# A two-part network on one core: the last tap of the causal convolutions on ScalarE, the gate function in place, two of three up-projection units and six z units by seven products, and several steps reordered

## What was changed

- Convolutions: the tap that is not shifted, with the bias, is computed by ScalarE (`last_tap`), straight from the bank for plain units, and from the combined tile for seven-product units; VectorE adds the other taps (`more_taps`). The convolved tile has three buffers, and the gate function writes in place.
- `SEVENS`: 12 of the 22 units per feed-forward layer, two of three; `Z_SEVENS`: six of the eight units of the z projection.
- Entering the second block: SyncE fetches the second weight unit only once x2 is complete, VectorE makes the squares, all row sums come after the first tile, and the wait for the small LRU weights stands at their first use. ScalarE tells of the last group's outputs in four steps.
- Entering the scan: the first rows are spread ahead of the barrier, the first two clamps come first, and ScalarE loads the exponential ahead of the barrier. The first step of undoing a norm's scale moves into the convolution loop.

```diff
-SEVENS = range(3, FT - 2, 2)
+SEVENS = [j for j in range(3, FT - 2) if j % 3 != 2]
...
+Z_SEVENS = 6
...
                 sp.wait_ge(sem(name), count)
+                if j == 1:
+                    sp.wait_ge(sem("x2_ready"), KT)
                 fill(TAIL0 + j, *tail[j])
...
                     act.activation(ym[:, k, META:], xT[:, k, :], ACT.Copy, scale=fin_g[:, k:k + 1]).then_inc(sem("ug_ready"), 1)
-                    act.activation(sqb[:, k, META:], xT[:, k, :], ACT.Square, scale=fin_w[:, k:k + 1]).then_inc(sem("squares"), 1)
                 at.h += KT
...
                         act.wait_ge(sem("ffn_conv"), at.ffn + j - 1)
+                    if j >= 3:
+                        act.wait_ge(sem("ffn_act"), at.ffn + j - 2)
                     if j in SEVENS:
...
                             o, free = tile_out(act, at, c == 1)
-                            act.activation(up[:, j % 2, c, 2 + a:], o[:, a:L], ACT.Copy).then_inc(free, 1)
+                            act.activation(up[:, j % 2, c, 2 + a:], o[:, a:L], ACT.Copy)
+                            last_tap(n, j, c, o[:, a2:L], a2).then_inc(free, 1)
                     if j >= 1:
                         ffn_gelu(j - 1, a2)
+                    if j in SEVENS:
+                        act.wait_ge(sem("seven_read"), at.seven)
+                        last_tap(n, j, 0, up[:, j % 2, 0, 2 + a2:], a2)
+                        last_tap(n, j, 1, up[:, j % 2, 1, 2 + a2:], a2).then_inc(sem("tap_ready"), 1)
                 ffn_gelu(FT - 1, a2)
...
+            def last_tap(n, j, c, src, a):
+                i = 2 * j + c
+                return act.activation(cv[:, j % 3, c, a:], src, ACT.Identity, scale=prm(f"f{n}_cw", 2 * 44 + i),
+                                      bias=prm(f"f{n}_cb", i))
             def ffn_gelu(j, a):
                 act.wait_ge(sem("ffn_conv"), at.ffn + j + 1)
...
+                act.activation(cv[:, j % 3, 0, a:], cv[:, j % 3, 0, a:], ACT.Gelu_apprx_tanh).then_inc(sem("ffn_gelu"), 1)
...
-            for n in range(2, ST):
+            for n in range(2, 4):
...
+            def z_silu(n):
+                for c in (n, n + 1):
+                    act.activation(zs[:, c, LATE:], zs[:, c, LATE:], ACT.Silu)
+            for i in range(Z_SEVENS):
+                first_of(zs[:, 4 + 2 * i, LATE:], LATE)
+                if i >= 1:
+                    act.wait_ge(sem("seven_read"), at.seven - 1)
+                    z_silu(2 + 2 * i)
+            act.wait_ge(sem("seven_read"), at.seven)
+            z_silu(2 + 2 * Z_SEVENS)
...
                     act.wait_ge(sem("ssm_conv"), n - 3)
-                act.activation(xp[:, n % 4, 3:], o[:, 0:L], ACT.Copy).then_inc(free, 1)
+                act.activation(xp[:, n % 4, 3:], o[:, 0:L], ACT.Copy)
+                if n >= 4:
+                    act.wait_ge(sem("ssm_silu"), n - 3)
+                act.activation(xv[:, n % 4, :], o[:, 0:L], ACT.Identity, scale=prm("ssm_cw", 3 * CT + n),
+                               bias=prm("ssm_cb", n)).then_inc(free, 1)
                 if n >= 2:
...
             conv_silu(CT - 1)
-            phase(act, 5)
+            arrive(act)
+            act.activation(lamc[:, 7:8], cst("eps"), ACT.Exp)
+            act.wait_ge(sem("phase"), 4 * 5)
...
                                          in1=xT[:, k, :], op0=ALU.mult, op1=ALU.add).then_inc(sem("x2_ready"), 1)
+            for k in range(KT):
+                dve.wait_ge(sem("x2_ready"), k + 1)
+                dve.scalar_tensor_tensor(out=sqb[:, k, META:], in0=xT[:, k, :], scalar=fin_w2[:, k:k + 1], in1=xT[:, k, :],
+                                         op0=ALU.mult, op1=ALU.mult).then_inc(sem("squares"), 1)
...
+            def more_taps(dst, src, w, taps, last, a=0):
+                for k in range(taps):
+                    ins = dve.scalar_tensor_tensor(out=dst, in0=src[:, a + k:k + L], scalar=w(k), in1=dst,
+                                                   op0=ALU.mult, op1=ALU.add)
+                    if k < taps - 1 or last is None:
+                        chain(ins)
+                    else:
+                        ins.then_inc(last, 1)
...
+                def tile_conv(j, c):
+                    i = 2 * j + c
+                    dst, src = cv[:, j % 3, c, a2:], up[:, j % 2, c, :]
+                    if j == 0:
+                        chain(dve.tensor_scalar(dst, src[:, a2 + 2:2 + L], prm(f"f{n}_cw", 2 * 44 + i), prm(f"f{n}_cb", i),
+                                                ALU.mult, ALU.add))
+                    more_taps(dst, src, lambda k: prm(f"f{n}_cw", k * 44 + i), 2, sem("ffn_conv") if c == 1 else None, a2)
...
-                    for c in range(2):
-                        if j == 0:
-                            dve.wait_ge(sem(f"bank_read{(at0 + c) % NL}"), (at0 + c) // NL + 1)
-                        elif j not in SEVENS:
-                            o, free = tile_out(dve, at, c == 1)
-                            dve.wait_ge(free, (at.out + 1) // NL)
-                        elif c == 0:
-                            seven_tiles(j % 2, a)
-                        i = 2 * j + c
-                        conv(cv[:, j % 2, c, a2:], up[:, j % 2, c, :], lambda k: prm(f"f{n}_cw", k * 44 + i),
-                             prm(f"f{n}_cb", i), 3, sem("ffn_conv") if c == 1 else None, a2)
-                    if j >= 1:
+                    if j in SEVENS:
+                        seven_tiles(j % 2, a)
...
+                        if j + 3 in SEVENS:
+                            weight_sums(first_unit[f"w_up{n}"] + j + 3, wsum)
+                        at.taps += 1
+                        dve.wait_ge(sem("tap_ready"), at.taps)
+                        tile_conv(j, 0)
+                        tile_conv(j, 1)
+                    else:
+                        for c in range(2):
+                            if j == 0:
+                                dve.wait_ge(sem(f"bank_read{(at0 + c) % NL}"), (at0 + c) // NL + 1)
+                            else:
+                                o, free = tile_out(dve, at, c == 1)
+                                dve.wait_ge(free, (at.out + 1) // NL)
+                            tile_conv(j, c)
+                        if j >= 1:
+                            gated(j - 1)
+                        if j + 3 in SEVENS:
+                            weight_sums(first_unit[f"w_up{n}"] + j + 3, wsum)
...
-                    if j + 3 in SEVENS:
-                        weight_sums(first_unit[f"w_up{n}"] + j + 3)
...
-            at.ub += KT
+            unit_halves(LATE, zhalf)
+            z_unit = first_unit["w_l1"] + 2
+            weight_sums(z_unit, zsum)
+            weight_sums(z_unit + 1, zsum)
...
+            for n in range(2, 4):
+                tile_skip(at, n % 2 == 1)
+            for i in range(Z_SEVENS):
+                n = 4 + 2 * i
+                seven_into(zs[:, n:n + 2, LATE:], zs_at + n * L + LATE, L, LATE)
+                if i + 2 < Z_SEVENS:
+                    weight_sums(z_unit + i + 2, zsum)
...
-            post_inverse(0)
-            for k in range(KT):
-                restore(k, 0)
...
-            for n in range(2, ST):
-                tile_skip(at, n % 2 == 1)
...
-                conv(xv[:, n % 4, :], xp[:, n % 4, :], lambda k: prm("ssm_cw", k * CT + n), prm("ssm_cb", n), 4,
-                     sem("ssm_conv"))
+                more_taps(xv[:, n % 4, :], xp[:, n % 4, :], lambda k: prm("ssm_cw", k * CT + n), 3, sem("ssm_conv"))
+                if n == 0:
+                    post_inverse(0)
+                elif n <= KT:
+                    restore(n - 1, 0)
...
-            dve.wait_ge(sem("ssm_cb"), 1)
...
+            ssm_clamp(0)
+            ssm_clamp(1)
+            dve.wait_ge(sem("ssm_cb"), 1)
...
+                    if q == QUADS - 1 and o % 2 == 0:
+                        pe.wait_ge(sem("ys_ready"), GROUPS + o // 2)
...
                     if c == 0:
-                        row_sum(KT - 2)
-                        row_sum(KT - 1)
+                        for k in range(KT - 2 if at.post else 0, KT):
+                            row_sum(k)
                 at.unit += 1
...
-            project(pe, at, ST // 2 - 1, lambda k: ub[:, k, LATE:], L, a=LATE)
+            project(pe, at, 1, lambda k: ub[:, k, LATE:], L, a=LATE)
+            at.halves += 1
+            pe.wait_ge(sem("dt_step"), 2)
+            project_seven(pe, at, Z_SEVENS, LATE, zsum, zhalf)
...
+            pe.wait_ge(sem("seven_read"), at.seven - 1)
...
+            pe.wait_ge(sem("dt_step"), 8)
+            ssm_rows((0, 1))
+            for b in range(NL):
+                pe.wait_ge(sem(f"bank_read{b}"), at.out // NL)
+            ssm_rows((2, 3))
+            stay_busy(5, 4)
+            phase(pe, 5)
+            for g in range(SG):
+                mm = pe.matmul(bank[0:META, 5, g * META:(g + 1) * META], xb[:, ST + g, T:L], xb[:, ST + SG + g, T:L],
+                               start=True, stop=True)
```

(17 more changed lines are left out.)

## The computation

```python
def second_block(...):                      # L = 16 meta tokens + 256 tokens, D_MODEL = 1024
    h = concatenate([meta, x])
    for i in range(2):                      # mixer 0: griffin_swa_mixer, mixer 1: mamba2_mixer
        h = h + rms_norm(mixer(rms_norm(h, pre), *mix), post)
        h = h + rms_norm(conv_ffn(rms_norm(h, f_pre), w_up, c_w, c_b, w_down), f_post)
    return h[:, N_META:]

def conv_ffn(u, w_up, conv_w, conv_b, w_down):          # D_FF_2 = 2816, 3 taps
    h = causal_dwconv(u @ w_up, conv_w, conv_b)
    g, up = jnp.split(h, 2, axis=-1)
    return (jax.nn.gelu(g, approximate=True) * up) @ w_down

def mamba2_mixer(u, w_in, conv_w, conv_b, dt_bias, a_log, d_skip, gate_norm, w_out):
    proj = u @ w_in
    z, xbc, dt = jnp.split(proj, [D_SSM, D_SSM + SSD_CONV_DIM], axis=-1)   # 2048, 4096, 32
    xbc = jax.nn.silu(causal_dwconv(xbc, conv_w, conv_b))                  # 4 taps
    ...
    dt = jax.nn.softplus(dt + dt_bias)
    y = ssd_chunked(...) + d_skip * xs
    y = y * jax.nn.silu(z)
    ...                                     # norm by groups, times gate_norm
    return y @ w_out
```

## Where the time went without the edit

| what | value |
|---|---|
| median of 3 runs | 2552.4 us (2549.09 to 2552.83) |
| the profiled execution's own time | 2548.19 us |
| its span in the trace | 2546.4 us |
| TensorE (PE) busy | 2336.7 us, 92% |
| VectorE (DVE) busy | 1067.9 us, 42% |
| ScalarE (ACT) busy | 536.2 us, 21% |
| mean granted TensorE clock | 0.968 |

### One profiled run, no edit

How to read it: one execution, slowest core, us unless ns; L and a number is a source line. 1 busy time by engine, 2 the same in 40 slices (tenths; PEclk the granted TensorE clock), 3 DMA queues, 4 the chain that set the end, 5 groups by cost and what they waited for, 6 DMA issues and landing times.

```text
span 2546.4 us, 34566 instructions
## 1 busy us (share of the span) xinstructions
PE 2336.7 (92%) x13918; PEld 1589.8 (62%) x13918; DVE 1067.9 (42%) x2319; ACT 536.2 (21%) x1308; POOL 60.1 (2%) x78
## 2 busy tenths in 40 slices
PE   7999998899998989879887777989999999999998
PEld 4898865685342433323332224869899888778998
DVE  3555656612211111102111012684875425776873
ACT  3000113502121112111111112452111211432110
POOL 1000000000000000000000000100000000010000
PEclk9999999999999999989998898999999999999999
DMA  8122352157999998999999997313433433214432
GB/s 340 67 104 99 146 217 97 50 201 268 404 419 421 418 421 360 407 421 421 421 420 421 421 421 299 132 67 133 147 141 114 178 143 139 83 73 143 151 122 108
DMA packets 86995, 608.53 MB, mean 239 GB/s; under 512 B 9568, under 2 KB 11744, under 8 KB 16144
## 3 DMA queue, kind: packets, MB, share of 16 engines
q1 hardware_dynamic: 86224, 602.49, 59.6%
q0 software_dynamic: 608, 3.78, 0.4%
HBM read 605.18 MB, written 1.05 MB: 238 GB/s over the span
## 4 chain that ended last, share of the span: by engine, by line
PE 71%; SPq 11%; DMA 11%; DVE 4%; issue 2%; ACT 2%; POOL 0%; DVEq 0%; POOLq 0%; ACTq 0%
PE bank L571 19%; SPq L1061 11%; PE bank L2680 9%; PE bank L691 7%; PE bank L3022 6%; DMA ring<-in_w_e 5%; PE bank L603 5%; DMA arena<-in_w_e 4%; PE bank L3027 3%; PE bank L3046 3%; PE bank L671 3%; PE bank L3055 1%; PE bank L2766 1%; PE bank L3222 1%; PE bank L2795 1%
## 5 line engine op out<-in xcount | busy, mean ns | idle before, releaser
L571 PE MATMUL bank<-arena,ring 128*128 128x272 f32 (+2 forms) x2176 | 495.7, 388 | 5.1 <-DMA ring<-in_w_proj 2.5
L571 PEld LDWEIGHTS bank<-arena,ring 128*128 128x128 f32 x2176 | 411.7, 191 | 77.1 <-DMA ring<-in_w_proj 2.8
L2055 DVE TENSOR_TENSOR arena<-bank,arena 128x256 f32<-128x256 f32 x56 | 23.7, 424 | 786.3 <-PE bank L2997 762.4
L3022 PE MATMUL bank<-arena 128*64 128x512 f32 x616 | 148.0, 611 | 8.3 <-DMA arena<-in_w_e 8.2
L2195 DVE SCALAR_TENSOR_TENSOR arena<-arena,par 128x272 f32<-128x272 f32 (+1 forms) x296 | 148.8, 503 | 10.5
L3027 PE MATMUL bank<-arena 128*32 128x512 f32 x800 | 115.9, 668 | 35.6 <-DMA arena<-in_w_e 35.5
L2680 PE MATMUL bank<-arena 128*128 128x256 f32 (+1 forms) x704 | 130.2, 341 | 0.0
L2680 PEld LDWEIGHTS bank<-arena 128*128 128x128 f32 x704 | 114.5, 191 | 11.6
L691 PE MATMUL bank<-arena 128*128 128x136 f32 (+2 forms) x912 | 105.7, 277 | 0.0
L3022 PE MATMUL bank<-ring,arena 128*64 128x512 f32 x416 | 100.9, 616 | 5.0 <-DMA ring<-in_w_e 4.9
L691 PEld LDWEIGHTS bank<-arena 128*128 128x128 f32 x912 | 104.7, 191 | 0.0
(11 more groups left out here) (512 smaller groups left out, 3334.9 us busy)
## 6 DMA issues: line engine op xcount, KB each, us to landing
arena<-in_w_e SPq DMA_DIRECT2D x207, 1024.0 KB, 25.9
ring<-in_w_e SPq DMA_DIRECT2D x151, 1024.0 KB, 25.9
ring<-in_w_up SPq DMA_DIRECT2D x44, 1024.0 KB, 4.8
ring<-in_w_l SPq DMA_DIRECT2D x37, 1024.0 KB, 4.8
con<-in_w_e SPq DMA_DIRECT2D x26, 1024.0 KB, 26.1
ring<-in_w_ada SPq DMA_DIRECT2D x24, 1024.0 KB, 6.2
ring<-in_w_proj SPq DMA_DIRECT2D x24, 1024.0 KB, 5.6
ring<-in_w_down SPq DMA_DIRECT2D x32, 704.0 KB, 4.1
```

Source lines behind the costliest of these rows:

```text
L571: mm = pe.matmul(o[:, a:n], ring[:, s, k * 256 + c * P:k * 256 + (c + 1) * P], rhs(k), start=(k == 0), stop=(k == KT - 1))
L3022: mm = pe.matmul(bank[q * PAIR:(q + 1) * PAIR, hidden_bank(g), :], xe[:, (g // CHUNK) % 2, k, s:s + PAIR], w[:, (2 * i + q) * 512:(2 * i + ...
```

## A guess before measuring

The prediction took TensorE as the bound where the change acts; 4.7 (feed-forward) + 1.5 (z projection) + 6.7 (second block's entry) + 3 (scan's entry) = 16 us off 2552.4 gave about 2537 us, range 2530 to 2546.

## On the chip

The edit saved 0.66% of the run time.

The changed kernel takes 2533.53 us (median of 4 runs, 2532.17 to 2537.73) against 2551.49 us before (2549.09 to 2552.83): ratio 0.9934, 95% interval 0.9919 to 0.9949. The prediction was 2537 us, with a range of 2530 to 2546. The profiled execution took 2532.17 us and its span is 2530.4 us, 16.0 us under the 2546.4 us of before. The medians lie 18.0 us apart; what follows accounts for the 16.0 us of the two traces.

What follows compares the result with a forecast made beforehand.

Steps and rivals of the forecast that it cites:

- TensorE sets the pace in the feed-forward layers: Both feed-forward layers: waits run through TensorE alone; three more seven-product units per layer save 3 x 0.84 + 3 x 0.71 = 4.7 us.
- The taps' move to ScalarE: Convolutions: two of six operations per unit leave VectorE, off the path; three units need 18 us of VectorE against TensorE's 20.3 us.
- The feared case: Seven-product units: VectorE, chained with ScalarE, needs 23 us per three units instead of 18; kernel 2571 us; slower: chance 0.02.
- The z projection gains 4.3 us and loses 3 us: Z projection: six seven-product units save 4.3 us, the third waits about 3 us for its bank, leaving about 1.5 us.
- Entering the second block: Second network's entry: first weight block fetched alone, squares on VectorE; second tile starts at 1569.3 us, 6.7 us earlier.
- Entering the scan gives 3 us: State-space scan entry: rows and clamps made ahead, exponential's table loaded, give back about 3 us of TensorE's 3.1 us wait for ScalarE.

## Afterwards

### Why the forecast time held, though three of its terms missed

The forecast of 2537 us (2530 to 2546) held: the kernel takes 2533.5 us. Its main cause was forecast: twelve more units (three in each feed-forward layer, six in the z projection) are computed by seven products of quarter blocks instead of as plain tiles, in stages where TensorE runs almost without a gap. They give 8.5 of the 16.0 us by which the profiled span fell; for the six feed-forward units this is shown by undoing them, for the six z units it is read from the stage's time in the two traces. The rest of the sum came out by misses that cancel, and that is luck.

- **TensorE sets the pace in the feed-forward layers, and three more units in each give 4.7 us together.** Right. The up projections got 2.55 and 2.12 us shorter, 4.67 us together. With nine such units per layer again, and all else changed, both stages took what they took before, 150.05 and 143.28 us.
- **The taps' move to ScalarE lies off the path.** Right for the feed-forward layers. The forecast gave VectorE 18 us of work in the 20.3 us of three units; it has 13.5 to 17.5 us with the move, and up to 19.2 us with all taps put back, where TensorE waits no more than with it: 147.51 and 141.16 us for the two stages. The feared case, 23 us of VectorE's work per three units, did not come.
- **The z projection gains 4.3 us and loses 3 us, as its third seven-product unit waits for VectorE.** The wait was there but ten times shorter. VectorE had read the first unit's banks by 2035.51 us, and TensorE, which waited for that, began the third unit at 2035.65 us, about 0.3 us late. The stage is 3.87 us shorter instead of 1.5 us.
- **Entering the second block, the first weight block fetched alone and row sums no longer paced by ScalarE start the second tile at 1569.3 us, 6.7 us earlier.** It started at 1570.73 us, 5.23 us earlier, and both reasons were wrong. TensorE started at 1561.63 us, as forecast; but the first tile took 5.27 instead of 3.7 us up to the row sums, with a wait of 1.27 us for "issue" in it. Of the 5.23 us, 1.90 us lie ahead of VectorE's first operation on the first block's result; from there to the first plain projection it takes 19.85 instead of 23.18 us, 3.33 us less. With the squares on ScalarE and the row sums between the matmuls again it still took only 20.24 us, and TensorE, once started, never waited for ScalarE. With the other weights requested at once it took 23.51 us. So the held back fetch is enough for the 3.33 us, but not by way of the first block: in that run it had been requested 34 us before TensorE started and takes a median 27.9 us to land. TensorE waited 4.02 us for "issue" while the DMA engines were fully busy, and then ran 14 matmuls in 5.13 us at a clock of 0.67. In the kernel before, the weight load ahead of the first matmul had waited 3.68 us for "issue" in the same way, and the clock was at 0.53 behind it.
- **Entering the scan gives 3 us.** Too high. From the last unit of the projection to the last group sums 2.15 us are gained (57.51 instead of 59.66 us): TensorE's 3.11 us wait is gone, but 1.99 us of matmuls without use now stand ahead of the barrier in its place. Behind the group sums TensorE idles for 2.4 us, as before, but then the granted clock is 0.66, where it had been 1.00, and eight matmuls take 3.39 instead of 1.98 us. 0.74 us are left. With the idle time filled by matmuls without use, in a single execution, the clock stayed at 1.00 and the 1.41 us were back; but it stayed at 1.00 too, with the gap left open, in the run that requested the weights at once, so what decides it stays open.
- **Not in the sum:** 1.51 us in window attention, where the clock of 1.00 held some 5 us longer than before, without an edit inside that stage.

Of the 1.90 us ahead of the first operation on the first block's result, 1.07 us are TensorE's wait for the last expert outputs, which fell from 1.66 to 0.59 us. It is 0.58 or 0.59 us in all seven traces of kernels where ScalarE announces these outputs in four steps; no run undid that edit alone. The other 0.8 us lie in the experts' stage, whose end moves by up to 4 us from run to run.

The forecast 15.9 us are thus 1.5 us too many at the entry of the second block and 2.3 us at the scan, and too few by 2.4 us at z and by 1.5 us in window attention, where no term stood. That makes 16.0 us.

About the wait for "issue", the Trainium skill, page "Runtime: NRT & Kernel Launch", section "Instruction fetch mechanics", says that a taken branch to instructions not yet loaded makes the engine fetch them by DMA before it goes on. The traces fit: TensorE jumps over a conditional block just ahead of the 4.02 us wait (none of the block's instructions are in the trace), and the queue of kind "instruction" has a packet in that time. In the changed kernel it has one too, with the DMA engines at a share of 0.27, and the wait is 1.15 us. No run isolates the fetch itself, so this reason is likely, not shown. Another wait for "issue", 0.4 to 1.7 us long, stands inside the first tile of the second block in all eight traces, that of the kernel before among them, and its cause is open too.

### What to carry to other kernels

Where one engine runs without a gap, the gain of less work on it can be forecast to a tenth of a microsecond from the two unit times (4.7 us against 4.67 us), as long as the helper's busy time fits the new period; count it from rows, and a share of 93 to 95% still fitted here. Ahead of a conditional block, try holding bulk transfers back: here weights requested before it cost 3.7 us more than the same weights requested behind it. A wait that is named "issue" is not a wait for the nearest tensor; look up when that tensor's transfer landed before you blame it.

### What the runs showed of the hardware

- The same idle gap of TensorE, 2.37 us behind the scan, went with a fallen clock in five traces (0.66 to 0.67, eight matmuls of 258 columns in 3.4 to 3.7 us) and with the full one in two (1.98 us), so a stage's time can shift by 1.4 us when an edit far ahead moves it in time. The window attention stage took 198.0 to 198.1 us in five of the seven traces with the change or most of it, and 199.7 and 200.2 us in two, without any edit inside it.
- The Trainium skill, page "TensorE: Matmul & The Clock Gate", section "HAM oscillation — how this bites in real kernels", warns that idle gaps of TensorE drop its clock in the middle of a kernel. The traces agree in part: behind the 2.4 us gap the granted clock was 0.66, which mixes the levels of 1.2 and 2.4 GHz, in five traces, and 1.00 in two.
- Entering the second block, 14 matmuls of 272 columns took 3.45 us at a clock of 1.00 behind a wait of 1.15 us, and 5.13 us at 0.67 behind a wait of 4.02 us.
